# Wide dilated attention with the stored tokens as loaded operand, and a reordered opening

**Profiler page.** How to read it: one execution, slowest core, us unless ns; L and a number is a source line. 1 busy time by engine, 2 the same in 40 slices (tenths; PEclk the granted TensorE clock), 3 DMA queues, 4 the chain that set the end, 5 groups by cost and what they waited for, 6 DMA issues and landing times.

```text
span 774.4 us, 12671 instructions; the slowest of 8 cores (766.4 to 774.4 us)
## 1 busy us (share of the span) xinstructions
PE 704.9 (91%) x5367; PEld 646.5 (83%) x5367; DVE 361.5 (47%) x639; ACT 223.0 (29%) x453; POOL 182.1 (24%) x112
## 2 busy tenths in 40 slices
PE   3866698899959998999999999999999999999996
PEld 2865688689959987888888878888999979999995
DVE  4344534421261224656747657455222231567775
ACT  5122324115351632221222212212210212443343
POOL 5411244000002581007005104200010000644442
PEclk9967799999989998999999999999999999999999
DMA  8982173401017643012010210210689999889960
GB/s 249 308 267 72 64 246 130 146 0 55 2 55 232 197 157 109 8 48 109 1 55 22 88 55 1 109 28 1 199 269 322 325 328 303 285 274 318 320 241 28
DMA packets 34922, 116.65 MB, mean 151 GB/s; under 512 B 3873, under 2 KB 7586, under 8 KB 34354
## 3 DMA queue, kind: packets, MB, share of 16 engines
q1 hardware_dynamic: 34002, 112.42, 44.7%
q10 hardware_dynamic: 864, 3.41, 1.3%
HBM read 113.20 MB, written 2.62 MB: 150 GB/s over the span
## 4 chain that ended last, share of the span: by engine, by line
PE 78%; DVE 10%; DMA 3%; issue 3%; ACT 3%; SPq 2%; POOL 1%; DVEq 0%; POOLq 0%; ACTq 0%
PE ps L1196 16%; PE ps L790 7%; PE ps L860 6%; PE ps L862 5%; PE ps L861 5%; PE ps L772 5%; PE ps L774 5%; PE ps L773 5%; PE ps L804 3%; PE ps L895 2%; PE ps L948 2%; DMA raw<-w_stream 2%; PE ps L991 2%; PE ps L979 2%; PE ps L1007 2%
## 5 line engine op out<-in xcount | busy, mean ns | idle before, releaser
L706 POOL TENSOR_TENSOR w_lo<-raw,w_hi 128x1024 fp32r<-128x1024 f32 x40 | 97.5, 2443 | 199.0 <-ACT w_hi L1840 197.5
L1196 PEld LDWEIGHTS ps<-xg,tail_raw 128*128 128x128 f32 x832 | 96.3, 190 | 1.5
L1196 PE MATMUL ps<-xg,tail_raw 128*128 128x130 f32 x832 | 97.1, 275 | 0.0
L860 PE MATMUL ps<-w_hi,h_hi 128*128 128x256 f32 x256 | 75.0, 293 | 0.7
L790 PE MATMUL ps<-h_own,raw 128*128 128x130 f32 x576 | 70.6, 281 | 4.9 <-DVE attn L1383 4.7
L790 PEld LDWEIGHTS ps<-h_own,raw 128*128 128x128 f32 x576 | 69.3, 197 | 6.0 <-issue 5.3
L861 PE MATMUL ps<-w_lo,h_hi 128*128 128x256 f32 x256 | 73.3, 286 | 0.0
L862 PE MATMUL ps<-w_hi,h_lo 128*128 128x256 f32 x256 | 73.2, 286 | 0.0
L772 PE MATMUL ps<-h_hi,w_hi 128*128 128x512 f32 (+1 forms) x192 | 72.1, 376 | 0.4 <-DVE attn L1312 0.3
L774 PE MATMUL ps<-h_hi,w_lo 128*128 128x512 f32 (+1 forms) x192 | 68.1, 355 | 0.0
L773 PE MATMUL ps<-h_lo,w_hi 128*128 128x512 f32 (+1 forms) x192 | 68.0, 354 | 0.0
(11 more groups left out here) (287 smaller groups left out, 1343.6 us busy)
## 6 DMA issues: line engine op xcount, KB each, us to landing
tail_raw<-w_stream SPq DMA_DIRECT2D x102, 512.0 KB, 7.3
raw<-w_stream SPq DMA_DIRECT2D x92, 512.0 KB, 6.4
x_raw<-x SPq DMA_DIRECT2D x8, 512.0 KB, 14.7
attn<-mem SPq DMA_DIRECT2D x2, 512.0 KB, 6.3
mem_keys<-attn ACTq DMA_DIRECT2D x1, 1024.0 KB, 8.8
mem_values<-attn ACTq DMA_DIRECT2D x1, 1024.0 KB, 5.4
mk<-mem_keys SPq DMA_DIRECT2D x1, 1024.0 KB, 22.6
mv<-mem_values SPq DMA_DIRECT2D x1, 1024.0 KB, 14.6
```

What stands on the lines that cost most here:

```text
L706: pool.tensor_tensor(lo, raw_tile(n), hi.bitcast(F32), ALU.subtract).then_inc(w_ready, 1)
L860: pe.matmul(out_ap, hi[:, k, tokens], w_hi[:, place, k, :], start=(k == 0), stop=False)
L1196: last = pe.matmul(ps[:, pair_bank(key), j * Q:(j + 1) * Q], raw_tile(n)[:, k, :], source[:, k, :], start=(k == 0), stop=(k == NK - 1))
```

**Timings so far.**

| | before |
|---|---|
| median of 3 runs | 777.33 us (777.25 to 791.33) |
| the profiled execution | 776.15 us |
| its span on the slowest core | 774.4 us |
| TensorE busy | 704.9 us (91%) in 5367 products |
| VectorE, ScalarE, GpSimd busy | 361.5, 223.0, 182.1 us |
| chain that ended last: TensorE, VectorE, DMA | 78%, 10%, 3% |
| 112.42 MB in the main DMA queue | 44.7% of 16 engines' span |

**Reference program.**

```python
DIL_GROUPS = ((128, 1), (512, 4), (2048, 16))

def dilated_group(q, k, v, window, dil):
    # Query t attends t, t-dil, ..., t-window.
    ...
    s = jnp.einsum('bnqrhe,bnkrhe->bnrhqk', qb, kk).astype(jnp.float32) * scale
    ...
    s = s - slopes[:, None, None] * (dil * step).astype(jnp.float32)
    s = jnp.where(valid[:, None, None], s, NEG)
    m = jnp.max(s, axis=-1, keepdims=True)
    p = jnp.exp(s - m)
    den = jnp.sum(p, axis=-1, keepdims=True)
    o = jnp.einsum('bnrhqk,bnkrhe->bnqrhe', (p / den).astype(v.dtype), vv)
```

**Patch.** The loaded operand of all wide scores becomes a block of 128 stored tokens (every eighth one), and the moving operand is the absorbed queries of both groups side by side, 196 or 200 columns. The scores come out with tokens on the partitions, so VectorE scales them by the tokens' norms and TensorE turns them back. The softmax acts on the turned scores; the probabilities are turned again, both groups into one array `pT`, and one set of products weighs the tokens for both. In the opening the queries of the far group come first and memory keys are placed between turned keys and absorbed queries; x is loaded in pieces after later tiles and the bias tables after tile 22.

```diff
-    order = [("mk", n) for n in range(4)]
-    order += [("q", 2, 0), ("q", 2, 1), ("mk", 4), ("q", 2, 2), ("q", 2, 3), ("mk", 5), ("kt", 2, 0), ("kt", 2, 1), ("mk", 6),
-              ("kt", 2, 2), ("kt", 2, 3), ("mk", 7), ("q", 1, 0), ("q", 1, 1), ("mv", 0), ("mv", 1), ("q", 1, 2), ("q", 1, 3),
-              ("kt", 1, 0), ("kt", 1, 1), ("mv", 2), ("mv", 3), ("kt", 1, 2), ("kt", 1, 3)]
-    order += [("mv", i) for i in range(4, 8)]
+    order = [("q", 2, h) for h in range(DIL_H)] + [("mk", 0), ("mk", 1), ("kt", 2, 0), ("kt", 2, 1), ("mk", 2), ("kt", 2, 2), ("kt", 2, 3),
+             ("mk", 3), ("q", 1, 0), ("q", 1, 1), ("mk", 4), ("q", 1, 2), ("q", 1, 3), ("mk", 5), ("kt", 1, 0), ("kt", 1, 1), ("mk", 6),
+             ("kt", 1, 2), ("kt", 1, 3), ("mk", 7)] + [("mv", i) for i in range(8)]
...
-EARLY = ([("mk", n) for n in range(4)]
-         + [("q", 2, 0), ("q", 2, 1), ("mk", 4), ("q", 2, 2), ("q", 2, 3), ("mk", 5), ("kt", 2, 0), ("qp", 2, 0), ("mk", 6),
-            ("kt", 2, 1), ("qp", 2, 1), ("mk", 7), ("q", 1, 0), ("q", 1, 1), ("x_sums",), ("mv", 0), ("q", 1, 2), ("q", 1, 3),
-            ("kt", 1, 0), ("qp", 1, 0), ("mv", 1), ("kt", 1, 1), ("qp", 1, 1)])
+EARLY = ([("q", 2, h) for h in range(DIL_H)] + [("mk", 0), ("mk", 1), ("kt", 2, 0), ("mk", 2), ("qp", 2, 0), ("kt", 2, 1), ("mk", 3),
+         ("qp", 2, 1), ("q", 1, 0), ("q", 1, 1), ("mk", 4), ("q", 1, 2), ("q", 1, 3), ("mk", 5), ("kt", 1, 0), ("mk", 6), ("qp", 1, 0),
+         ("kt", 1, 1), ("mk", 7), ("qp", 1, 1), ("x_sums",), ("mv", 0), ("mv", 1)])
...
-X_UNDER = {("q", 2, 0): 0, ("q", 2, 1): 1, ("mk", 4): 2, ("q", 2, 2): 3, ("mk", 5): 4, ("qp", 2, 0): 5, ("mk", 6): 6, ("qp", 2, 1): 7}
+X_UNDER = {("q", 1, 0): 0, ("q", 1, 1): 1, ("mk", 4): 2, ("q", 1, 2): 3, ("q", 1, 3): 4, ("mk", 5): 5, ("mk", 6): 6, ("mk", 7): 7}
+X_AFTER = {8: 0, 10: 1, 12: 2, 14: 3, 16: 4, 18: 5, 20: 6, 21: 7}
...
+            def load_tables():
+                mid_cols, far_cols = (slice(DIL_AT[g], DIL_AT[g] + DIL_N[g]) for g in (1, 2))
+                sp.wait_ge(slope_out, 16)
+                sp.dma_start(small[:, 108:111], slopes_dram).then_inc(slope_in, 16)
+                for h in range(DIL_H):
+                    sp.dma_start(mid_rows[32 * h:32 * h + 32, :], bias_dil[0:P:STEP_MID, mid_cols]).then_inc(wide_table_in, 16)
+                for i in range(NB):
+                    sp.dma_start(far_rows_in[FAR_X * i:FAR_X * (i + 1), :], bias_dil[0:P:NB, far_cols]).then_inc(wide_table_in, 16)
+                for t in range(HALO):
+                    rows = slice(2 * DIL_H * t, 2 * DIL_H * t + DIL_H)
+                    sp.dma_start(edge_rows[rows, DIL_FIRST[1] - t:S - t],
+                                 bias_dil_halo[t:t + 1, mid_cols].to_broadcast([DIL_H, DIL_N[1]])).then_inc(wide_table_in, 16)
+                    rows = slice(2 * DIL_H * t + DIL_H, 2 * DIL_H * (t + 1))
...
+            for n in range(2, RAW):
+                load(n)
...
+            for n in range(RAW, W_TAIL):
                 load(n)
+                if n in X_AFTER:
+                    load_x(X_AFTER[n])
+                if n == 22:
+                    load_tables()
...
-            for a in range(4):
+            for c in range(NB):
+                s, r = divmod(c, 4)
+                first, n = (0, FAR_0 + MIDS) if s == 0 else (FAR_0, MIDS + FAR_1)
                 for k in range(NK):
-                    for r in range(4):
-                        c = 4 * a + r
-                        last = pe.matmul(ps[32 * r:32 * r + 32, SC, a * SLOTS:(a + 1) * SLOTS], qp_far[:, k, 32 * c:32 * c + 32],
-                                         far_tokens(x_raw[:, k, :], c), start=(k == 0), stop=(k == NK - 1),
-                                         tile_position=(0, 32 * r))
-            last.then_inc(wide_s, 1)
-            for k in range(NK):
-                for j in range(4):
-                    row = x_raw[:, k, :]
-                    tokens = mid_tokens(row, 2 + j, MID_FIRST - 1) if j < 2 else far_tokens(row, 12 + j)
-                    last = pe.matmul(ps[32 * j:32 * j + 32, SC + 1, 0:MID_HALO if j < 2 else SLOTS], q_edge[:, k, 32 * j:32 * j + 32],
-                                     tokens, start=(k == 0), stop=(k == NK - 1), tile_position=(0, 32 * j))
-            last.then_inc(wide_s, 1)
-            for r in range(4):
-                for k in range(NK):
-                    last = pe.matmul(ps[:, SC + 2 + r // 2, (r % 2) * MID:(r % 2 + 1) * MID], qp_mid[:, k, r * P:(r + 1) * P],
-                                     mid_tokens(x_raw[:, k, :], r), start=(k == 0), stop=(k == NK - 1))
-            last.then_inc(wide_s, 1)
+                    last = pe.matmul(tile_bank(c)[:, 0:n], x_raw[:, k, c::NB], qp_all[:, k, r, first:first + n],
+                                     start=(k == 0), stop=(k == NK - 1))
+                if c % 2:
+                    last.then_inc(wide_s, 1)
...
+            def score_turns(i):
+                key = ("rows", i)
+                pe.wait_ge(s_turned, 4)
+                wait_bank(key)
+                if i == 1:
+                    pe.wait_ge(s_edge_ok, 3)
+                    for s in range(2):
+                        last = pe.transpose(ps[0:4 * DIL_H, FILL[key] % 2, s * P:(s + 1) * P],
+                                            s_edge[:, s].rearrange("p t g h -> p (t g h)"), idn[:, :])
+                else:
+                    for b in range(4):
+                        source = s_far[:, b * P:(b + 1) * P] if i == 0 else s_mid[:, (i - 2) * 2 + b // 2, b % 2, :]
+                        last = pe.transpose(ps[:, FILL[key] % 2, b * P:(b + 1) * P], source, idn[:, :])
+                last.then_inc(pj_ready, 1)
+            for i in range(4):
+                score_turns(i)
...
+            pe.wait_ge(pj_free, FILL["wide", 3] + 1)
+            pe.wait_ge(tb_free, TURN[token_key(2 * NB - 1)] + 1)
             for k in range(NK):
-                cols, key = slice(k * P, (k + 1) * P), ("far", k)
-                if k == 0:
-                    pe.wait_ge(tb_free, TURN["wide", 0] + 1)
-                wait_bank(key)
-                out_ap = pj(key, HALF).rearrange("p (b c q) -> p b c q", b=2, c=NB)
-                for c in range(NB):
-                    last = pe.matmul(out_ap[:, :, c, :], by_token[:, c, cols], pT_far[:, c, :, :], start=True, stop=True)
-                last.then_inc(pj_ready, 1)
-                if k == 0:
-                    pe.wait_ge(tb_free, TURN["wide", 3] + 1)
-                for i in range(2):
-                    if k >= 2:
-                        pe.wait_ge(mid_free, 2 * (k - 2) + i + 1)
-                    width = (OWN, MID_COLS)[i]
-                    for j in range(2):
-                        r = 2 * i + j
-                        for s in range(2):
-                            last = pe.matmul(ps[:, mid_bank(k, i), j * width:(j + 1) * width], by_token[:, 4 * s + r, cols],
-                                             pT_mid[:, r, s, 0:width], start=(s == 0), stop=(s == 1))
-                    last.then_inc(mid_full, 1)
+                cols = slice(k * P, (k + 1) * P)
+                if k >= 2:
+                    pe.wait_ge(u_free_dve, k - 1)
+                    pe.wait_ge(u_free_act, k - 1)
+                for r in range(4):
+                    bank_no, at = (u_bank(k, 0), 2 * P * r) if r < 2 else (u_bank(k, r - 1), 0)
+                    widths = (3 * 64, 3 * 64) if r < 2 else (FAR_0 + OWN + DIL_H, 200)
+                    for s in range(2):
+                        first = at + FAR_0 * s
+                        last = pe.matmul(ps[:, bank_no, first:first + widths[s]], by_token[:, 4 * s + r, cols], pT[:, r, s, 0:widths[s]],
+                                         start=(s == 0), stop=(s == 1), skip_group_check=True)
+                    if r % 2:
+                        last.then_inc(u_full, 1)
...
+            for i in range(4):
+                s, first = divmod(2 * i, 4)
+                banks_of = ps[:, SC + i, 0:400].rearrange("p (c q) -> p c q", c=2)
+                scales = x_rt8[:, 2 * i:2 * i + 2]
+                far_at, far_n = far_scores(2 * i)
+                dve.wait_ge(wide_s, i + 1)
+                dve.tensor_tensor(s_far[:, i * P:(i + 1) * P].rearrange("p (c h m) -> p c h m", c=2, h=DIL_H),
+                                  banks_of[:, :, far_at:far_at + far_n].rearrange("p c (h m) -> p c h m", h=DIL_H)[:, :, :, 0:FAR_X],
+                                  scales.unsqueeze(2).unsqueeze(3).to_broadcast([P, 2, DIL_H, FAR_X]), ALU.mult)
+                mids = banks_of[:, :, mid_scores(2 * i):mid_scores(2 * i) + MIDS].rearrange("p c (h x) -> p c h x", h=DIL_H)
+                dve.tensor_tensor(s_mid[:, first:first + 2, s, :].rearrange("p r (h x) -> p r h x", h=DIL_H), mids[:, :, :, 0:MID_X],
+                                  scales.unsqueeze(2).unsqueeze(3).to_broadcast([P, 2, DIL_H, MID_X]), ALU.mult).then_inc(s_turned, 1)
...
+                gain = col[:, C_MIX + k:C_MIX + k + 1]
```

(137 more changed lines are left out.)

479 lines of the change are left out of this document (209 added, 270 removed).

**Estimate beforehand.** The prediction took TensorE to bound the kernel, starved in the opening. Gains of 25 (opening), 17 (scores) and 11 us (weighing) sum to 53 us, giving 724 us, between 704 and 748.

**Effect.** Change in run time: -1.5%.

| | before | changed |
|---|---|---|
| median | 777.29 us | 764.98 us |
| ratio to the kernel before, 95% interval | | 0.985 (0.9817 to 0.9884) |
| span of the slowest core | 774.4 us (core 4) | 763.3 us (core 7) |
| TensorE busy | 704.9 us in 5367 records | 706.9 us in 5069 records |

The kernel is 12 us or 1.5% faster; 53 us were forecast, and more than 2% with a chance of 0.92, so the time lies far outside the forecast range. Medians are over all executions, while ratios leave out those in which one die ran at a lower clock. The changed kernel, measured once more on another chip, gave a ratio of 0.9869 (0.9847 to 0.9891).

A forecast was written before the change was run, and what follows sets the result against it.

The forecast's parts named there:

- opening: waits filled, better clock: TensorE from 40 to 98 us: new order recovers most of 19.4 us idle and some clock, less about 5 us; gain 25 us.
- scores, with their waits and turns: Wide scores of 34.9 us become 64 contiguous products, 12 us, plus about 6 us of transposes and VectorE waits; gain 17 us.
- weighing, and the serial split behind it: Weighing of 15.2 + 8.9 + 8.7 us falls to 14, plus 3 for probabilities; gain 14, cut to 11 by splitting x.
- strided loaded tokens as dear as before: Wide scores: each product stays at 0.46 us, 30 us in all; part of the 782 us case; slower had chance 0.03.
- the sentence on the other side: Strongest counter-case: dear strided score products, evictions stalling both wide stages, late tables holding back TensorE; about 782 us.
- The 32.8 us before: Weighing in the kernel before, given as 15.2 + 8.9 + 8.7 us, the third a second shape of the same line.
- a new wait behind the later bias tables: Opening: tables moved back stand before the last memory key tile, a new wait of about 5 us.
- The waits for VectorE and the turning of the scores: Wide scores: score transposes and waits for VectorE to rescale and evict add about 6 us.

**Why the prediction was wrong.**

The direction was right and most of the size was not: 53 us were forecast, 12 came. By stage:

| step of the forecast | gain forecast, us | gain measured, us |
|---|---|---|
| opening: waits filled, better clock | 25 | 9.0 as a mean of the eight cores, 5.6 between the slowest |
| scores, with their waits and turns | 17 | 0.9 between the slowest |
| weighing, and the serial split behind it | 11 | 5.0 between the slowest (5.7 less 0.7) |

The wide stages as a whole, from the first score to the dilated branch, gained 3.4 us as a mean of the cores, where 28 were forecast.

**Main cause of the small gain: the new score products take 30.65 us, not 12.** They were forecast as 64 contiguous products of 0.18 us, so that the scores would fall from 34.9 to 18 us. A product took 0.479 us, and the scores take as long as before. Two mistakes of about the same size lie in that price. The products are not contiguous: they load every eighth token, which turns 21.4 us into 30.65. And one fp32 product was priced at half its cost, 12 us for what would be 21.4 even with neighbouring tokens.

**Tokens at a stride are a slow operand, loaded or moving.** The new scores load 128 tokens that stand eight elements apart and then stream 196 or 200 contiguous columns. The load sets the pace: 239 ns a record, 30.65 us in all, against 167 ns in the weighing products, which are as wide and load neighbouring elements. With neighbouring tokens loaded the scores took 24.1 us at a clock of 0.88, which is the pace of the columns; with half the columns and strided tokens they still took 30.6 us. The kernel before paid for a stride on its moving side: with its moving tokens made contiguous its score stage fell from 34.9 to 20.3 us and the whole kernel from 775.85 to 763.45 us. The change moved the stride to the other side of the product. Nor would the new form win without any stride: 21.4 us and 4.1 us of waits and turns are more than those 20.3. The Trainium skill, "SBUF — State Buffer", section "Door 1: The DMA port swizzle", says that an access that crosses into a new 16-byte line pays a penalty, and that at least two accesses in a line are needed for full bandwidth. The runs agree for these products: strides of four and eight fp32 elements leave one token in a line, and both are slow. The same passage puts the stride that is free at four for fp32; here stride four was not free (286 ns a record of 160 moving columns against 140 contiguous), and the measurement decides. The forecast had put "strided loaded tokens as dear as before" only into the sentence on the other side; as a price of the scores (30 us in all) that was what happened.

**The size of an fp32 product was halved.** The forecast took 3.9 us for 16 records as 16 products, but they are eight products, and so it priced a product of 200 columns at 0.18 us, 64 of them at 12 us. The profile writes two records for one fp32 product, so 64 products are 128 records. At 167 ns that is 21.4 us for the weighing and would be 21.4 for the scores without the stride. The gain forecast for the weighing was therefore too large: its products were to fall to 14 us with 3 more for the probabilities; they fell to 21.4 with 3.6 for the probabilities, and the stage gained 5.7 us. Two slips of the sum pull opposite ways in this term. The 32.8 us before were busy times of overlapping groups, which took 28.9 us one after the other, and 32.8 less 14 and 3 is 15.8 and not the 14 that the forecast wrote. The Trainium skill, "FP8 and Floating Point Precision", section "TensorE Precision Notes", says that true fp32 takes four passes through the array. The widths here agree: 2 times 167 ns are close to 4 times 200 columns at 2.4 GHz, 333 ns.

**The opening.** Forecast were 25 us: most of 19.4 us of idle time between 40 and 98 us, some clock, less about 5 us for a new wait behind the later bias tables. It is 9.0 us shorter by the mean of the cores and 5.6 on the slowest. That the new order fills waits was right, and it is the larger part of the measured gain: with x and the tables put back near their early places, the scores started at 118.4 us instead of 133.0. The price of the later tables was right too: with the tables four tiles later the scores started 5.2 us earlier. The step that failed is the gain ahead of that price, 14.6 us where the forecast needed 30. In the same 58 us 12.2 us of idle time are left of the 19.4, while the clock rose from 0.63 to 1.00 and from 0.78 to 0.84. And the forecast put no price on the sums of squares, which cost TensorE 13.0 us in place of 2.8. With the sums of own queries and memory cut to one block of eight the scores started 5.7 us earlier, since GpSimd takes the memory's root ahead of the first weight split and TensorE waits for both. About 10 of the missing 16 us were traced to no cause by a run: TensorE still waits 27.7 us in the opening, 9.2 of them for the first own tokens, and it works 7.3 us longer than before.

**What was right.** The waits for VectorE and the turning of the scores (forecast 6 us) are the 4.1 us between the last score product and the first memory value. Nothing changed behind the wide stages. The forecast took 3 us off the weighing's gain because the split of x stays serial behind it; that stretch is only 0.7 us longer (11.9 to 12.6).

What stays open: which part of the new opening (own queries first, or memory keys between turned keys) brings how much of the 14.6 us was not taken apart, nor were the 10 us missing from the opening traced. The gains of later tables, shorter sums and neighbouring loaded tokens are shown in their stages, not in the whole time.

**What to carry to other kernels.**

Before an operand is moved to the other side of a product, ask whether its access pattern is what costs: a strided fp32 read took about the same time per element loaded (239 ns for 128 at stride eight) or moving (286 ns for 160 at stride four). Neighbouring tokens took that cost away on both sides; what it costs to bring the right tokens side by side was not measured. Count instructions in the program and records in the profile, and price a product from the pair; the fp32 products here have two records. When a reduction is handed to TensorE as one-column products, its price is the number of products and not their width (0.11 to 0.18 us a record of one column here, beside 0.167 for 200 columns), and other engines may stand behind its result.

**What the runs showed of the hardware that was not expected.**

The same strided tokens are also loaded when they are turned, and there the stride lengthens the load but not the pace (the changed kernel, first the strided turns, then those of contiguous key weights):

```profile
L803 PEld LDWEIGHTS ps<-idn,x_raw x64: 188/194/230, 163.5 to 181.9; 128*128 128x128 f32 x64
...
L887 PEld LDWEIGHTS ps<-idn,raw x64: 137/141/230, 38.1 to 95.8; 128*128 128x128 f32 x64
```

Four strided turns take 0.46 us in the chain, 115 ns each, and four contiguous ones 0.45 us. A turn has one record where a product has two; a strided load lasts 194 ns against 141 contiguous, where the products have 336 against 190. Why a transpose reads the same elements faster was not tested.

With half the columns not even the length of a record moved (402 ns median in both): where a load sets the pace, narrower products save nothing. A lower granted clock costs nothing there either: at clocks of 0.89, 0.94 and 1.00 the strided scores of half width kept 238 or 239 ns a record, while those with neighbouring tokens went from 175 ns at 0.96 to 188 at 0.88.
